# The transposes of the values, the x products and the second projection fill of levels 3 and 5: their order on TensorE

### Which function is being tuned?

```python
qkv = jax.nn.silu(dwconv_centred(qkv, conv_w))
...
a_mat = jnp.where(strict, bc[..., :, None] * kk * decay, 0.0)
rhs = jnp.concatenate([vc * bc[..., None], kc * (bc * jnp.exp(gc))[..., None]], axis=-1)
sol = lax.linalg.triangular_solve(a_mat, rhs, left_side=True, lower=True, unit_diagonal=True)
u, w = sol[..., :dv], sol[..., dv:]
...
v_new = u_i - jnp.einsum('bhcd,bhde->bhce', w_i, s)
s = s * gl_i[..., None, None] + jnp.einsum('bhcd,bhce->bhde', kd_i, v_new)
```

### What does the change do?

In every level the x products and the second fill are issued straight after the first fill. The transposes of the values (levels 3 and 5), with the waits ahead of them, follow behind those and stand before the y products.

```diff
                 for q in range(2):
                     p(2 * lv + q)
                 filler(3 * lv)
+                if lv:
+                    for q in range(2):
+                        x(2 * lv + q)
+                filler(3 * lv + 1)
                 if lv == 3:
 
                     pe.wait_ge(silv, h + 1)
...
                 if lv == 5:
                     pe.wait_ge(vhd, h * 5 + TOK_DONE[0])
                     pe_turn_values(pe, h, 2)
-                if lv:
-                    for q in range(2):
-                        x(2 * lv + q)
-                filler(3 * lv + 1)
                 for q in range(2):
                     y(2 * lv + q)
                 filler(3 * lv + 2)
```

### What does the profiler show before the change?

How to read it: one execution, slowest core, us unless ns; L and a number is a source line. 1 busy time by engine, 2 the same in 40 slices (tenths; PEclk the granted TensorE clock), 3 DMA queues, 4 the chain that set the end, 5 groups by cost and what they waited for, 6 DMA issues and landing times. The chain is left out here.

```text
span 1184.5 us, 21986 instructions; the slowest of 8 cores (1173.2 to 1184.5 us)
## 1 busy us (share of the span) xinstructions
PE 1019.2 (86%) x8697; PEld 878.3 (74%) x8697; DVE 661.9 (56%) x1510; ACT 464.8 (39%) x1168; POOL 198.2 (17%) x188
## 2 busy tenths in 40 slices
PE   5866899997967889989988988889899888789998
PEld 2434679786656677777877876877778788789998
DVE  0672046543348666667677677666576654336740
ACT  3370131434252455465455455453654553120000
POOL 0251001000233023212240330332122200000000
PEclk9756899899888998999999999989999899889999
DMA  9996582340120110110110111101100580398944
GB/s 277 282 272 181 170 260 101 107 123 21 36 93 2 53 41 1 52 41 1 52 42 1 52 42 50 43 2 52 41 2 34 154 297 2 92 352 284 293 172 159
DMA packets 52697, 128.35 MB, mean 108 GB/s; under 512 B 4452, under 2 KB 31796, under 8 KB 51573
## 3 DMA queue, kind: packets, MB, share of 16 engines
q1 hardware_dynamic: 52597, 126.95, 33.5%
HBM read 126.30 MB, written 0.63 MB: 107 GB/s over the span
## 5 line engine op out<-in xcount | busy, mean ns | idle before, releaser
L1197 PE MATMUL dn_bank<-h_hi,dn_w_lo 128*128 128x440 f32 (+1 forms) x384 | 149.0, 388 | 0.0
L1197 PE MATMUL dn_bank<-h_hi,dn_w_hi 128*128 128x440 f32 (+1 forms) x384 | 147.1, 383 | 0.7 <-ACT conv_in L1524 0.7
L1197 PE MATMUL dn_bank<-h_lo,dn_w_hi 128*128 128x440 f32 (+1 forms) x384 | 144.6, 376 | 0.0
L1771 DVE TENSOR_TENSOR p_masked<-dn_bank,constants 128x448 f16<-128x448 f32 x96 | 52.2, 585 | 65.1 <-PE dn_bank L1283 64.4
L1915 POOL TENSOR_TENSOR decay_rows<-decay_rows,constants 128x512 f32<-128x512 f32 (+1 forms) x32 | 38.0, 1218 | 288.5 <-DMA decay_rows<-decay_rows_dram 288.5
L1582 ACT ACTIVATE x_half<-dn_bank 128x448 f16<-128x448 f32 x96 | 45.0, 515 | 82.1 <-PE dn_bank L1297 81.6
L1197 PEld LDWEIGHTS dn_bank<-h_hi,dn_w_hi 128*128 128x128 f32 x384 | 74.0, 193 | 3.6 <-issue 1.1
L1197 PEld LDWEIGHTS dn_bank<-h_lo,dn_w_hi 128*128 128x128 f32 x384 | 73.7, 192 | 3.2
L1197 PEld LDWEIGHTS dn_bank<-h_hi,dn_w_lo 128*128 128x128 f32 x384 | 73.5, 191 | 2.9
L235 PE MATMUL ps_own<-h_attention,own_w 128*128 128x130 f32 (+1 forms) x512 | 66.8, 289 | 8.5 <-DMA own_w<-in_w_aq 5.0
L1672 DVE SCALAR_TENSOR_TENSOR v_conv<-conv_in,vectors,v_conv 128x436 f32<-128x436 f32 (+2 forms) x96 | 70.6, 736 | 1.9
(11 more groups left out here) (336 smaller groups left out, 2380.3 us busy)
## 6 DMA issues: line engine op xcount, KB each, us to landing
mix_w_ada<-in_w_ada SPq DMA_DIRECT2D x16, 1024.0 KB, 12.5
dn_w_next<-in_w_up SPq DMA_DIRECT2D x24, 512.0 KB, 5.5
down_w<-in_w_down SPq DMA_DIRECT2D x8, 1408.0 KB, 11.7
late_w<-in_w_up SPq DMA_DIRECT2D x20, 512.0 KB, 5.9
ffn_w_ada<-in_w_ada SPq DMA_DIRECT2D x8, 1024.0 KB, 8.8
dn_w_raw<-in_w_dn SPq DMA_DIRECT2D x16, 512.0 KB, 5.1
decay_rows<-decay_rows_dram SPq DMA_DIRECT2D x8, 960.0 KB, 4.5
x_line<-in_xT SPq DMA_DIRECT2D x8, 853.0 KB, 17.5
```

The source lines that it names most:

```text
L1197: mm = pe.matmul(out, (w_lo if v == 2 else w_hi)[tile][:, k, :], (core.h_lo if v == 1 else core.h_hi)[:, k, t0:t0 + n], start=(k == 0 and ...
L1771: dve.tensor_tensor(pm[:, q, 0:k, :].rearrange("p c (b s) -> p c b s", s=1 << lv), packed(q, q, 1 << lv), level_mask(lv, q), ALU.mult).the ...
```

### What were the times without the change?

| | |
|---|---|
| time, median of 3 runs | 1191.38 us (lowest 1189.75) |
| profiled execution | 1186.28 us, span of its slowest core 1184.5 us |
| spans of the 8 cores | 1173.2 to 1184.5 us, mean granted clock 0.928 to 0.933 |
| TensorE busy | 1019.2 us (86%) |
| VectorE busy | 661.9 us (56%) |
| ScalarE busy | 464.8 us (39%) |
| one head of the DeltaNet | about 80 us; TensorE busy 70 to 71 of 80 |

### Faster or slower?

Change in run time: -1.5%.

| | before | after |
|---|---|---|
| time, median | 1191.07 us (lowest 1189.75) | 1173.13 us (lowest 1172.32) |
| ratio, after to before | | 0.985, 95% interval 0.9831 to 0.987 |
| profiled execution | 1186.28 us | 1173.31 us |
| mean span of the 8 cores in it | 1179.9 us | 1165.8 us |

The medians are over four runs of each kernel. In some executions the cores of one die run slower, whatever the kernel (one of the four of each, 1283.48 and 1193.73 us, was such), and the ratios and the cuts of the traces leave such runs and cores out, but the medians do not.

The account below looks back on a forecast made before the run. The prediction took TensorE to pace the delta-rule part, idle 17.5 us over 8 heads for the values' SiLU. It summed 10.7 + 5 to near 15 us, discounted to 14: 1191.4 - 14 = 1177 us, range 1171 to 1186.

Parts of the forecast that it names:

- The first term: Level 3 of every head: x products and second fill run inside the SiLU wait, saving 1.3 us a head, 10.7 us.
- The second term: Level 3 y products, half-clock stretch after the full wait: 1.6 us more in four of eight heads, some 5 us back.
- Level 5, nothing either way: At level 5 only three transposes move and no SiLU is waited for, so no gain or loss.
- The discount for waits that surface later: VectorE's convolutions and the start of the next head: later waits lower the gain from near 15 to 14 us.

### Why was the prediction right, and where a term was off?

**Main cause, as measured.** In every head TensorE stood still for 2.2 us, waiting for ScalarE to finish the SiLU of the values. Its queue is in order, so the x products and a piece of projection work stood behind that wait though their inputs were there. Moved ahead of it, they run inside the idle time: the wait fell from 17.5 to 5.4 us over 8 heads, and level 3, from its p to its y products, from 5.77 or about 7.4 us to 4.35 us in every head. With the SiLU left out, so that there is no wait, the new order gained nothing: level 3 took 3.46 us against 3.35 in the old one. With the move made in level 3 alone the kernel took 0.9868 of the time before, near the full change's 0.985. The Trainium skill says the same of the queue, in "TensorE: Matmul & The Clock Gate", section "Step-by-step: what each phase is for": matmuls stay in program order, and only weight loads are pulled ahead. The trace agrees: in the kernel before, the x products began 2.9 us after their mask was ready (549.26 to 552.12).

**The first term, 1.3 us a head from filling the wait, 10.7 us.** Right in mechanism and nearly in size: 5.77 to 4.35 is 1.42 us a head, 11.4 us over eight.

**The second term, half-clock stretches behind the wait, 5 us.** Right in direction, off in how it comes about. Some heads of the kernel before ran part of level 3 at 1.2 GHz behind the wait. The prediction counted four of eight; it was five on the core that it read, and 32 of 64 over the eight cores. Level 3 lost all of these stretches, 17.8 - 11.4 = 6.4 us a core. But the start of the heads cost 3.0 us more. TensorE idles there for 3.8 us, and in every head of both kernels the products behind that ran at 1.2 GHz for a time. Leaving out the first head of each core, it was 3.4 us on average in 55 of 56 heads before; after, it was 5.8 us in 29 of 56, where the clock fell while TensorE still idled. Net 3.4 us. The prediction had looked for waits that surface later, and not for the slow stretch behind another idle time to grow. When TensorE was kept busy through the old wait with products of no use, the same thing showed alone: no slow level 3, the longer slow stretch at the start of 43 of 56 heads, a ratio of 0.998 with an interval that holds 1. The Trainium skill, in "TensorE: Matmul & The Clock Gate", section "What's actually happening", puts it that the default state is throttled and activity releases the throttle. This trace agrees so far as the slow stretches came behind idle time; the same idle time of 3.8 us was followed by 3.4 us at the lower clock in some heads and by 5.8 us in others.

**Level 5, nothing either way.** It costs 0.7 us in all: x and the fill moved ahead of three transposes where there was no idle time to fill, and the y products came 2.93 us after the p products instead of 2.81. The prediction put at nothing what is a small cost, and one that the timed ratio does not resolve (0.9973, interval 0.9942 to 1.0004, with level 5 alone moved).

**The discount for waits that surface later.** The start of the next head showed hardly a new wait: the wait for the normalised keys at the start of the heads was 36.7 to 37.8 us on the eight cores before and 36.6 to 37.6 us on seven of them after; the slowest core after had 40.1 us, as its last head waited 7.1 us where the longest of before's last heads waited 5.1. What took the discount's place was the clock.

**The sum.** 11.4 + 3.4 - 0.7 = 14.1 us, all of the difference between the mean spans of the two traces, against a forecast of 14. That the two agree so closely is in part luck: the forecast was 10.7 + 5, which is 15.7 and not the "near 15" of its text, less a discount down to 14 for waits that hardly came, and the slower head starts took what the discount had set aside. The timed medians lie 17.9 us apart; most of the other 4 us is that the profiled execution of the kernel before, at 1186.28 us, ran faster than any of its timed runs (lowest 1189.75). Why it did stays open. On another chip the move in level 3 alone shortened the mean span of the eight cores by 13.9 us, over 4 runs against 16 of the kernel before, which is near the 14.1. The forecast of 1177 us with a range from 1171 to 1186 held the 1173.13 us.

### What carries over to other kernels?

When an in-order engine waits, list what stands behind the wait in its queue and look up when each item's input was ready; the gain is the part that fits into the idle time, and where there is no idle time the same move gives nothing or costs a little. Don't count the slow-clock stretch behind a removed idle time as won: look at the next idle stretch, behind which the slow clock may now last longer. And when two orders differ by less than the time of the slowest core scatters, compare the mean span of the cores and the cuts of the traces.

### What did the runs show of the hardware?

A slow-clock stretch that went came back in part elsewhere. With 2.2 us of idle time in level 3, 32 of 64 heads ran part of that level at 1.2 GHz, and 1 or 2 of 56 heads had the long slow start (mean granted clock 0.50 over the first 4.4 us of the head, and 0.61 or more in the others). With 0.7 us of idle time it was none and 23 to 29 of 56; with 0.7 us of it and busy work in the gap none and 43; with 1.36 us of it none and 8; with no wait at all none and 12 of 28. The idle time ahead of a head start was 3.8 us in most heads of all these kernels. So the idle time ahead of a stretch does not by itself tell how long the slow clock lasts behind it; why 1.36 us gave so few long ones these runs do not explain.

Leaving a function out did not leave its table load out. ScalarE's load of the SiLU table took 1.28 us ahead of the values' SiLU; with that SiLU gone, the load stood ahead of the next one, that of the keys, and the part from the y products to the next head grew from 54.3 to 55.1 us a head. The Trainium skill, in "ScalarE: Activation LUTs", section "What ACT_TABLE_LOAD costs", gives about 1283 ns for the load, and the trace agrees:

```profile
L1537 ACT ACT_TABLE_LOAD x8 | 10.3, 1283 | 0.1
```

This row is from the kernel without the SiLU of the values, and L1537 is the SiLU of the keys; in the kernel with it, that line had one load and the line of the values' SiLU had eight.
